# Recurrence products merged into wider ones, and squares added in pairs for the norm sums

**Profile.** One profiled execution on the slowest core, in us unless ns is written; L12 is line 12 of the kernel. 1 busy time (PEld: TensorE's weight loads), 2 busy tenths in 40 slices (PEclk: granted clock), 3 DMA queues, 4 the chain that ended last, 5 costly groups with the idle time before them and its releaser, 6 DMA issues. The chain is left out here.

```text
span 1905.5 us, 48562 instructions
## 1 busy us (share of the span) xinstructions
PE 1780.7 (93%) x21093; PEld 1669.7 (88%) x21093; DVE 1057.1 (55%) x2304; ACT 814.1 (43%) x1736; POOL 346.0 (18%) x258
## 2 busy tenths in 40 slices
PE   6999988878999999999999997888899999999997
PEld 5899777778989999999989986767788999999997
DVE  2433866654196483747453358575526828556563
ACT  4332654542265252434433256364325525334352
POOL 3234300021211103020223440001132030201111
PEclk8999999999999999999999999999999999999999
DMA  8763600001532323132227343000012132222311
GB/s 278 238 151 103 179 4 3 3 7 57 167 96 72 99 73 105 51 94 73 95 84 208 106 135 82 4 2 7 25 45 67 51 106 66 91 81 74 93 53 56
DMA packets 215949, 161.25 MB, mean 85 GB/s; under 512 B 21968, under 2 KB 213146, under 8 KB 215738
## 3 DMA queue, kind: packets, MB, share of 16 engines
q1 hardware_dynamic: 213818, 156.13, 27.9%
q0 software_dynamic: 1920, 2.03, 0.3%
HBM read 154.99 MB, written 3.15 MB: 83 GB/s over the span
## 5 line engine op out<-in xcount | busy, mean ns | idle before, releaser
L2374 DVE SCALAR_TENSOR_TENSOR x<-PS,mod,x 128x320 f32<-128x320 f32 (+2 forms) x240 | 90.8, 434 | 303.3 <-PE PS L982 303.3
L1017 PE MATMUL PS<-T_hi,wsplit 128*128 128x320 f32 x768 | 170.0, 309 | 0.0
L981 PE MATMUL PS<-in_hi,win 128*128 128x320 f32 x480 | 150.7, 321 | 1.6 <-ACT mix L1612 0.9
L758 POOL TENSOR_TENSOR SfR<-ring,SfR 128x768 fp32r<-128x768 f32 (+1 forms) x24 | 41.1, 1713 | 589.5 <-ACT SfR L1562 589.5
L982 PE MATMUL PS<-in_hi,win 128*128 128x320 f32 x480 | 144.9, 309 | 0.0
L981 PE MATMUL PS<-hid_hi,wsplit 128*128 128x320 f32 x440 | 133.2, 311 | 0.0
L982 PE MATMUL PS<-hid_hi,wsplit 128*128 128x320 f32 x440 | 132.5, 309 | 0.0
L1017 PEld LDWEIGHTS PS<-T_hi,wsplit 128*128 128x128 f32 x768 | 128.4, 188 | 0.0
L1017 PE MATMUL PS<-h_hi,wsplit 128*128 128x320 f32 x576 | 127.6, 309 | 0.0
L1017 PE MATMUL PS<-T_lo,wsplit 128*128 128x320 f32 x384 | 118.7, 309 | 0.0
L1756 ACT ACTIVATE mix<-PS 128x256 f32<-128x256 f32 x240 | 77.7, 388 | 93.5 <-PE PS L1338 64.6
(11 more groups left out here) (491 smaller groups left out, 5600.8 us busy)
## 6 DMA issues: line engine op xcount, KB each, us to landing
ring<-in_w_ada SPq DMA_DIRECT2D x48, 1024.0 KB, 7.5
ring<-in_ffn_w_in SPq DMA_DIRECT2D x88, 512.0 KB, 5.0
ring<-in_ffn_w_out SPq DMA_DIRECT2D x16, 768.0 KB, 4.2
ring<-in_ffn_w_out SPq DMA_DIRECT2D x16, 640.0 KB, 4.0
ring<-in_w_in SPq DMA_DIRECT2D x8, 1024.0 KB, 6.4
ring<-in_w_in SPq DMA_DIRECT2D x10, 512.0 KB, 5.6
ring<-in_w_in SPq DMA_DIRECT2D x16, 256.0 KB, 5.4
ring<-in_w_out SPq DMA_DIRECT2D x16, 256.0 KB, 6.5
```

The costliest lines, as they stand in the source:

```text
L758: nc.gpsimd.tensor_tensor(lo, raw_w, hi, SUB).then_inc(wl_ready(), 1)
L981: mm(lat[:, 0:TH], w, v[:, 0:TH], start=(n == 0), stop=(n == total - 1))
L1017: last = mm(bank[:, 0:TH], (w_lo if p == 1 else w_hi)[:, k, :], (v_lo if p == 2 else v_hi)[:, k, :], start=(q in (A11, A12, S1_) and k == ...
L2374: last = V.scalar_tensor_tensor(x[:, m, a:b], bank[:, at:at + b - a], mod[:, gate_at + m, s:s + 1], x[:, m, a:b], MUL, ADD)
```

**Starting point.**

| what | before |
|---|---|
| time, median of 3 (lowest to highest) | 1908.6 us (1905.27 to 1909.2) |
| profiled execution: time, span | 1907.33 us, 1905.5 us |
| mean granted TensorE clock | 0.983 |
| instructions | 48,562 |
| PE busy, matmuls | 1780.7 us (93%), 21,093 |
| DVE, ACT, POOL busy | 1057.1 us, 814.1 us, 346.0 us |
| issue, in the chain that ended last | 2% |

**Reference program.**

```python
def rwkv_scan(s0, r, w, k, v, kk, a, reverse):
    def step(S, inp):
        r_t, w_t, k_t, v_t, kk_t, a_t = inp
        S = (S * w_t[:, :, None, :]
             - jnp.einsum('bhvk,bhk->bhv', S, kk_t)[..., None] * (kk_t * a_t)[:, :, None, :]
             + v_t[..., None] * k_t[:, :, None, :])
        return S, jnp.einsum('bhvk,bhk->bhv', S, r_t)
...
def rmsnorm(x, g):
    xf = x.astype(jnp.float32)
    y = xf * lax.rsqrt(jnp.mean(xf * xf, axis=-1, keepdims=True) + RMS_EPS)
    return (y * g.astype(jnp.float32)).astype(x.dtype)
```

**Change tried.**

`products` makes b times a and b times r in one matmul, and k times both in another. `token_tiles` also builds, per chunk, a tile that has k of one chunk and b of the other on the two halves of the partitions: k is transposed twice, and b in two halves, one by a matmul with the identity. `first_inverse` takes both heads in one matmul over 128 partitions for one of its two outputs. The step behind the level loop transposes v twice into the bank that it then writes, and ScalarE copies 384 columns in place of 256. The state products and the output products each become one matmul over 128 partitions where there were two over 64. For the norms GpSimd adds the squares of tiles 0 and 1, 2 and 3, 4 and 5, and TensorE sums the three pairs and the last two tiles.

```diff
 FFN0 = UNIT_OF[("gate", 0)]
+PAIR_ENDS = (1, 3, 5)
 ROW_EARLY, ROW_LATE = (0, 1, 2, 3, 6, 7), (4, 5)
...
         KK1 = mixv(25736 - T, T)
-        assert pb[3] + 1920 <= 25736 - T
+        assert pb[3] + 2048 <= 25736 - T
         TOK = [mix[:, b:b + 512].rearrange("p (a t) -> p a t", a=4) for b in pb]
...
         T0 = [mix[:, b + 1408:b + 1536].rearrange("p (a t) -> p a t", a=2) for b in pb]
-        UG = [mix[:, b + 1536:b + 1792].rearrange("p (h a t) -> p h a t", h=2, a=2) for b in pb]
-        Qt = [mix[:, b + 1792:b + 1920].rearrange("p (c t) -> p c t", c=2) for b in pb]
-        tA, tK, tB, tV = range(4)
-        KA, KR, BA, BR = range(4)
+        GV = [mix[:, b + 1536:b + 1920].rearrange("p (a h t) -> p a h t", a=3, h=2) for b in pb]
+        Qt = [mix[:, b + 1920:b + 2048].rearrange("p (c t) -> p c t", c=2) for b in pb]
+        tA, tKB, tV = 0, 1, 3
+        KA, BA, KBR = 0, 2, (1, 3)
...
-        def b_and_br(p, r, hd):
-            at, step = pb[p] + 256 + 64 * hd, 704 + 192 * hd
+        def b_and_br(p, r, hd, ck):
+            at = pb[p] + 128 * (tKB + ck) + 64 * hd
+            step = pb[p] + 768 + 256 * hd + 64 * KBR[ck] - at
             return mix[r, at:at + 2 * step].rearrange("p (a t) -> p a t", t=step)[:, :, 0:64]
...
         sq_used = sig("sq_used", 2 * (KT - 1))
+        sq_pair = sig("sq_pair", 6)
         h_scaled = sig("h_scaled", 2 * KT)
...
                 unit_diagonals(4)
+
+                def add_squares(la, which, k):
+
+                    e.wait_ge(sq_ready.sem, sq_ready.upto(la, which * KT + k + 1))
+                    nc.gpsimd.tensor_tensor(sq[:, 1, :], sq[:, 1, :], sq[:, 0, :], ADD).then_inc(sq_pair(), 1)
+
                 for u in range(NPROJ, FFN0):
                     weight_low(u)
+                    k = u - NPROJ - 2
+                    if k in PAIR_ENDS:
+                        add_squares(l, 1, k)
                 e.wait_ge(fin_st.sem, fin_st.upto(l, 128))
...
                     weight_low(u)
+                    k = u - (NUNIT - KT) - 2
+                    if k in PAIR_ENDS:
+                        add_squares(l + 1, 0, k)
...
+                def pair_part(which, k):
+
+                    if k < KT - 2 and k not in PAIR_ENDS:
+                        return
+                    la = l if which else l + 1
+                    if k in PAIR_ENDS:
+                        e.wait_ge(sq_pair.sem, sq_pair.upto(l, (0 if which else 3) + k // 2 + 1))
+                        quarters(ps[5], onesD[:, 0:32], k - 1, KT, sq[:, 1, :]).then_inc(sq_used(2), 2)
+                    else:
+                        norm_part(la, which, k)
+
                 def last_part(k):
...
-                    e.wait_ge(sq_ready.sem, sq_ready.upto(DEPTH, k + 1))
-                    for at, c0, step in ((0, 0, 128), (128, NL, 0)):
-                        for c in range(4):
-                            last = mm(ps[5][32 * c:32 * c + 32, at:at + 128], onesD[:, 0:32],
-                                      sq[:, k % 2, c0 + step * c:c0 + step * c + 128],
-                                      start=(k == 0 and at == 0), stop=(k == KT - 1), skip_group_check=True)
-                    last.then_inc((sq_used if k < KT - 1 else nsum_ready).sem, 1)
+                    if k in PAIR_ENDS:
+                        e.wait_ge(sq_pair.sem, sq_pair.upto(l, 3 + k // 2 + 1))
+                    else:
+                        e.wait_ge(sq_ready.sem, sq_ready.upto(DEPTH, k + 1))
+                    if k in PAIR_ENDS or k >= KT - 2:
+                        for at, c0, step in ((0, 0, 128), (128, NL, 0)):
+                            for c in range(4):
+                                last = mm(ps[5][32 * c:32 * c + 32, at:at + 128], onesD[:, 0:32],
+                                          sq[:, k % 2, c0 + step * c:c0 + step * c + 128],
+                                          start=(k == 1 and at == 0), stop=(k == KT - 1), skip_group_check=True)
+                        last.then_inc((sq_used if k < KT - 1 else nsum_ready).sem, 2 if k in PAIR_ENDS else 1)
                     if k >= 1:
...
                         e.wait_ge(tok_sb.sem, tok_sb.upto(l, 4 * g + n + 1))
-                        tiles = [(hd, rows_of[hd], rows_of[ck], rows_of[1 - ck],
+                        tiles = [(hd, ck, rows_of[hd], rows_of[ck], rows_of[1 - ck],
                                   slice(128 * t + 64 * ck, 128 * t + 64 * ck + 64)) for ck in range(2) for hd in range(2)]
-                        for hd, hs, cs, os, c in tiles:
-                            mm(ps[2 * p + hd][os, 128:192], H[hs, B_ + d, c], H[hs, A_ + d, c], start=True, stop=True)
-                        for hd, hs, cs, os, c in tiles:
-                            mm(ps[2 * p + hd][cs, 0:128], H[hs, K_ + d, c], H[hs, d:d + 3:2, c], start=True, stop=True)
-                        for hd, hs, cs, os, c in tiles:
-                            last = mm(ps[2 * p + hd][cs, 192:256], H[hs, B_ + d, c], H[hs, R_ + d, c],
+                        for hd, ck, hs, cs, os, c in tiles:
+                            out = ps[2 * p + hd][os, 0:256].rearrange("p (a t) -> p a t", a=4)
+                            mm(out[:, 2:4, :] if ck else out[:, 2:0:-1, :], H[hs, B_ + d, c], H[hs, d:d + 3:2, c],
+                               start=True, stop=True)
+                        for hd, ck, hs, cs, os, c in tiles:
+                            out = ps[2 * p + hd][cs, 0:256].rearrange("p (a t) -> p a t", a=4)
+                            last = mm(out[:, 0:2 + 2 * ck:1 + 2 * ck, :], H[hs, K_ + d, c], H[hs, d:d + 3:2, c],
                                       start=True, stop=True)
...
                         tr(b0[:, 384:512], H[:, K_ + d, c], ident)
-                        tr(b1[:, 256:384], H[:, B_ + d, c], ident)
+                        mm(b0[64:128, 384:512], H[:, B_ + d, 128 * t:128 * t + 64], ident, start=True, stop=True)
+                        tr(b1[:, 256:384], H[:, K_ + d, c], ident)
+                        tr(b1[0:64, 256:384], H[:, B_ + d, 128 * t + 64:128 * t + 128], ident)
                         tr(b1[:, 384:512], ush[:, 4 + ht, c], ident).then_inc(tok_ps(), 1)
...
                                start=True, stop=True)
-                            last = mm(ps[2 * p][cs, 64 * hd:64 * hd + 64], eye64[os, :], T0[p][os, hd, :],
-                                      start=True, stop=True)
+                        for ck in range(2):
+                            last = mm(ps[2 * p][rows_of[ck], 0:128], ident[:, 64 - 64 * ck:128 - 64 * ck],
+                                      T0[p].rearrange("p h t -> p (h t)"), start=True, stop=True)
                         last.then_inc(xy_ps(), 1)
...
                             e.wait_ge(xy_sb.sem, xy_sb.upto(l, gx + 5 * ng + n + 1))
+                            for ck in range(2):
+                                tr(ps[2 * p][:, 128 + 128 * ck:256 + 128 * ck], ush[:, 4 + ht, 128 * t:128 * t + 128], ident)
                             for hd, ck, cs, os in halves:
-                                last = mm(ps[2 * p][cs, 128 * hd:128 * hd + 128], XY[p][cs, hd, :],
+                                out = ps[2 * p][os, 0:384].rearrange("p (a h t) -> p a h t", a=3, h=2)
+                                last = mm(out[:, 0:2 + ck:1 + ck, hd, :], XY[p][cs, hd, :],
                                           a_and_w1(p, cs, hd), start=True, stop=True)
...
                             e.wait_ge(ug_sb.sem, ug_sb.upto(l, base + n + 1))
-                            quads = [(rows_of[hd], hd, ps[2 * p + ck], rows_of[ck], slice(64 * hd, 64 * hd + 64))
+                            quads = [(rows_of[hd], hd, ck, ps[2 * p + ck], rows_of[1 - ck], slice(64 * hd, 64 * hd + 64))
                                      for hd in range(2) for ck in range(2)]
-                            for o, hd, b, r, ho in quads:
-                                mm(b[o, 0:128], UG[p][r, hd, 0, :], b_and_br(p, r, hd), start=True, stop=True)
-                            for o, hd, b, r, ho in quads:
-                                mm(b[o, 128:192], TOK[p][r, tK, ho], TOK[p][r, tV, ho], start=True, stop=False)
-                            for o, hd, b, r, ho in quads:
-                                mm(b[o, 128:192], TOK[p][r, tB, ho], UG[p][r, hd, 1, :], start=False, stop=True)
-                            for o, hd, b, r, ho in quads:
-                                mm(b[o, 192:256], TOK[p][r, tV, ho], LP[p][r, hd, KR, :], start=True, stop=False,
-                                   skip_group_check=True)
-                            for o, hd, b, r, ho in quads:
-                                last = mm(b[o, 192:256], UG[p][r, hd, 1, :], LP[p][r, hd, BR, :], start=False,
-                                          stop=False, skip_group_check=True)
+                            for o, hd, ck, b, os, ho in quads:
+                                mm(b[o, 0:128], GV[p][os, 0, hd, :], b_and_br(p, os, hd, ck), start=True, stop=True)
```

(18 more changed lines are left out.)

**After the run.** Run time went up by 2.2%.

The changed kernel takes 1949.95 us (median of four runs, 1946.76 to 1952.28) against 1906.93 us before (also the median of four runs, so it differs a little from the table above): 43.0 us more, a ratio of 1.0225 with a 95% interval from 1.0203 to 1.0247. The forecast was slower, but the time lies 21 us above the top of the range.

The account below looks back on a forecast made before the run. TensorE was taken to bound the kernel or take turns with ScalarE and VectorE, counted pair by pair. Terms 12.5 + 3.5 + 1 - 4 - 3 - 1 gave 9 us slower: 1917.5 us, range 1901 to 1929.

Parts of the forecast that it names:

- Token tiles: Per pair ahead of the products, four transposes become five and an identity matmul: 0.33 us more, 12 to 13 us for 40 pairs.
- The step behind the levels: Two added transposes per pair, paced by ScalarE's copies, so only a group's last counts: about 0.35 us per group, 3.5 us.
- First inverse: In the recurrence, the changed first inverse adds perhaps 1 us, mostly under VectorE.
- State and output products: In the recurrence, fused products stay about as they are; the state products may save 1 us by less filling.
- Issue gaps: Fewer matmuls mean fewer TensorE issue gaps, such as 4.7 us before line 1329: 3 us saved.
- Norm sums: In the norms, nine sets of four matmuls and three larger final-norm ones go: together 3 to 5 us saved.
- The other side: Issue, not streaming, paces small matmuls and added transposes hide under copies: time near 1899 us; chance of faster 0.24.

**Why the prediction was right in its direction and wrong in its size.**

The prediction said slower by 9 us, to 1917.5 us (1901 to 1929). The kernel became 43.0 us slower, 1949.95 us.

**What failed.** The step that failed is the one by which everything was priced: that a small matmul costs its columns, shared by four when four quarters of the array run side by side, and alone otherwise. By it the wider products cost nothing and only the new transposes counted. It left out that TensorE loads the weights of the next matmul ahead only while the tile shape (64 by 64, 128 by 64 or 128 by 128 rows and columns of the array) stays the same. In the changed kernel the load behind a change starts no earlier than its matmul, with a start 0.20 us behind the last in place of 0.11 and the next one 0.17 us on: 0.15 us per change. The change puts two into each of four steps of a pair (token tiles, first inverse, applying the inverse, state and output products), eight per pair, 320 in all. The Trainium skill, page "TensorEngine Tiling (Array Packing)", section "Key Properties", states that changing the tiling mode, and not just the tile, drains the TensorE; the trace agrees, and puts about 0.15 us on it here.

**The main cause, and what shows it.** It is these changes of shape. With the same transposes and identity matmul but all but one of the eight changes taken out, the kernel took 1919.95 us: 30.0 of the 43.0 us are gone. A part of that is not shape: going back to eight small products in the first inverse also saves columns, at most about 4 us (an estimate: 0.10 us for 40 pairs, from the 0.22 and 0.12 us of four products of 128 and 64 columns). Two parts with equal work bear it out. With one identity matmul of each token tile made full size, as many matmuls and columns, the kernel took 1937.17 us, 12.8 us less. With the same matmuls of two steps grouped over four pairs it took 1935.83 us, 14.1 us less.

**What the clock hides.** TensorE of the kernel before stood at 1.2 GHz for 64.5 us of its trace, that of the changed kernel for 19.8 us. Through the timed runs of all eight kernels a straight line with one slope gives 1.1 us per thousandth of mean granted clock (an estimate from the times and clocks of these runs; issue gaps stand just ahead of several falls, so it is not the price of the clock alone). At equal clock the change then costs some 49 us, of which 36 go with the changes taken out.

**Term by term.**
- Token tiles: forecast 0.33 us per pair, measured 0.62 us (from 1.87 to 4.35 us per group of four). The work was right: three transposes alone, put into the kernel before, made it 1.31 us per group, so 0.33 per pair. Two changes of shape make the other 0.29 us.
- The step behind the levels (applying the inverse): forecast 0.35 us per group, measured 1.97 us. I took ScalarE's copies for its pace. But its products run two and two, 0.44 us per pair, and ScalarE's copies of 0.39 us started 0.44 us apart, so TensorE was the pace already, the transposes' 0.22 us per pair were on the path in full, and two changes came on top. After the change ScalarE waits 0.46 us for TensorE before each copy.
- First inverse: forecast 1 us in all, measured 10.3 us; with the small products put back the step took 2.84 us per group, as in an undisturbed group before.
- State and output products: forecast to save 1 us. They went from 2.95 us in an undisturbed group to 4.31 us. Over ten groups this shows as 5.1 us only, mostly because the kernel before had 6.8 us of issue gaps there, and the changed one has none.
- Issue gaps: forecast to fall by 3 us, they fell by 7.0 us in the recurrence, from 27.7 to 20.7 us. Fewer instructions need not be the reason: with one tiny matmul added per pair, in another shape, the kernel before also lost 10.6 us of them.
- Norm sums: forecast to save 3 to 5 us. Everything outside the recurrence fell by 11.0 us, and the two stretches that hold most norm sums by 4.2 and 4.4 us; a part of that is the clock. In the changed kernel with the full-size identity matmul these stretches have as much time at 1.2 GHz as before (6.8 and 10.2 us against 6.8 and 9.9), and they are 2.2 and 2.9 us shorter: 5 us, so the forecast held. A set costs 0.61 us by starts, above the 0.3 to 0.5 us that I read from its busy time, since its own shape also needs a change there and back. The norm part alone took 1894.90 us, 15.5 us less than the kernel before beside it; 6.6 us of that lie in the unchanged recurrence, with less time at 1.2 GHz (10.2 us against 22.1). At equal clock some 9 us remain by the line above. Why the clock and the gaps differ is open.

Against the norm part alone, the whole change is 55 us slower: 30 us that went with the shape changes (at most 4 of them columns), and 25 us for the added transposes, what remains of changes, and what went with the clock.

**What the forecast had right.** The added transposes stand on the path (three of them alone made the kernel before 5.3 us slower), fusing by itself saved no time, and no wait of TensorE for GpSimd's additions shows at the norm sums. The other side that it named, 1899 us by less issue, did not come: TensorE's time between starts, not its instruction count, sets the pace.

**What to carry to other kernels.**

Before merging small matmuls, count the changes of tile shape per unit of work in the new order, and price each from a place in the trace where one shape follows another, by the distance of starts, not by busy time. Where shapes must mix, run all of one shape for several units and then all of the next, or give the odd matmul the shape of its neighbours, even at the cost of useless columns. And test a suspected cost by taking it out of the slow kernel: added to the kernel before, 0.47 us per pair showed as 3 us in all. Where a few microseconds matter, put the granted clock of the runs beside their times first.

**What was not expected of the hardware.**

- A transpose of 64 columns of weights with its output on partitions 0 to 63 did not count as a change among full transposes: in the changed kernel that of b's second half loads its weights ahead of its start, and the next one starts 0.11 us behind it; the two such transposes of the kernel with the full-size identity matmul stand 0.11 us from their neighbours as well. The identity matmul with 64 columns of weights and its output on partitions 64 to 127 did, 0.20 us and then 0.17 us. The two differ in being a transpose or a matmul and in the place of the output; which of these decides is not shown.
- Issue gaps move. The recurrence had 27.7 us of them before, 17.1 us when TensorE was held up by tiny matmuls, and 24.0 us when only the norms were changed. In three chains of states of the kernel before, a gap of 1.0 to 1.6 us stands just ahead of a fall of the granted clock to 1.2 GHz. Differences of some 5 to 10 us between kernels with much the same recurrence can come from there, and the runs here do not say what sets them.
